# Seven block products in place of eight for 16 of the 22 input tiles of the last projection

## The edit

Of the 22 input tiles, six are multiplied as before. The other sixteen, split into halves of eight tiles (index 1 and 2), with the tokens in two halves and the columns in two halves, are multiplied by seven block products in place of eight (a Strassen form): sums of activation blocks (`q11` to `q22`, token halves) and sums of weight blocks are formed, and the products are combined in the PSUM banks. The weight sums `c21+c22` and `c21+c11` are formed by adding transfers (GpSimd's queue), the other two by VectorE. The activations of the sixteen tiles are kept as one fp32 copy, and split into high and low part only as operands of a block product. A chunk of a block product is four input tiles by 512 columns. The core of the diff:

```diff
+ROW_K, ROW_BLOCK = 6, 8
+ROW_USES = 20
+ROW_A11, ROW_S1, ROW_A12, ROW_S2, ROW_S4, ROW_S3, ROW_A22, ROW_AGAIN = 3, 5, 7, 9, 11, 13, 15, 17
...
+        def row_use(u):
+
+            return 4 * u + 4 if u < ROW_A11 else 12 + 2 * (u - 2) if u < ROW_AGAIN else 44
...
@@ pool: adding transfers @@
+            for dst, c, begun in (([chain[:, h, :] for h in range(2)], c22, s_cr),
+                                  ([raw[:, 1 - h, :] for h in range(2)], c11, s_c3)):
+                for h in range(2):
+                    e.wait_ge(begun[h], 16)
+                    e.dma_start(dst[h], W[c + h:c + h + 1].rearrange("a p c -> (a p) c"),
+                                accum_op=ALU.add).then_inc(s_ca[h], 16)
@@ scalar @@
-            for c in range(2, S_DOWN):
-                prep(c % 2, after_half=True)
...
+            def row_high(u, src):
+                e.wait_ge(s_dm, row_use(u - 2))
+                e.activation(whi[:, u % 2, :], src, ACT.Copy).then_inc(s_whi, whi_out.up())
...
+            row_high_loaded(2)
+            e.wait_ge(s_ts, 1)
+            operand_high(op2h[:], t1_sum)
+            operand_high(op0h[:], q21)
+            row_high_loaded(ROW_A11)
+            row_high_loaded(ROW_A11 + 1)
+            e.wait_ge(s_ca[0], 16)
+            row_high(ROW_S1, chain[:, 0, :])
+            row_copies(ROW_A11, bank_21, row_copy_1)
...
@@ vector @@
-            lo(tile(actl, FT - 1), tD[:], tile(acth, FT - 1))
-            for c in range(2, S_DOWN):
-                prep(c % 2)
...
+            row_low_raw(2)
+            e.wait_ge(s_xt, 2 * TB)
+            e.wait_ge(s_val, val.now())
+            token_sum(t1_sum, q11, q12, ALU.subtract)
+            e.wait_ge(s_ts, 1)
+            token_sum(q11, t1_sum, q22, ALU.add)
+            token_sum(q12, q12, q22, ALU.subtract)
+            row_low_raw(ROW_A11)
+            operand_low(3, op2l, t1_sum, op2h)
+            operand_low(4, op0l, q21, op0h)
+            row_low_raw(ROW_A11 + 1)
+            e.wait_ge(s_ts, 2)
+            token_sum(q21, q21, q11, ALU.subtract)
+            for h in range(2):
+                row_low(ROW_S1 + h, chain[:, h, :])
+                chain_sum(h)
+            operand_low(5, op1l, q11, op1h)
+            row_low_raw(ROW_A12)
+            row_low_raw(ROW_A12 + 1)
+            operand_low(6, op2l, q22, op2h)
...
+            row_low_raw(ROW_AGAIN)
+            row_low_raw(ROW_AGAIN + 1)
+            row_low(ROW_AGAIN + 2, chain[:, 0, :])
+            e.wait_ge(s_gout, 16)
+            e.wait_ge(s_sqv, sqv.next(4))
+            for b, d in ((2, 1), (3, 1), (0, 0), (1, 0)):
+                early_half(b, d)
+            for i in range(2):
+                e.wait_ge(s_dm, 45 + i)
+                z0 = zr[:, 2 + i, 0:T]
+                TT(z0, bank_12[i], row_copy_2[i], ALU.subtract).then_inc(s_dr, 1)
+                e.wait_ge(s_sqv, sqv.next())
+                TT(z0, z0, gout[:, 0:T], ALU.mult).then_inc(s_do, own.up())
+                output_row(2 + i)
+            for i in range(2):
+                e.wait_ge(s_dm, 47 + i)
+                e.wait_ge(s_sqv, sqv.next())
+                TT(zr[:, i, T:], bank_21[i], gout[:, T:], ALU.mult).then_inc(s_do, own.up())
+                output_row(i)
@@ tensor @@
+            for u in range(ROW_A11):
+                e.wait_ge(s_w, w_in.next())
+                for b, d in ((0, 0), (1, 0), (2, 1), (3, 1)):
+                    if u == 0 and b == 2:
+                        turn_x(TB - 1)
+                    part_done(plain_rows(u, b, d, u == 0, u == ROW_A11 - 1))
+            e.wait_ge(s_tok, 2)
+            block_rows(ROW_A11, bank_21, op1h, op1l, True)
...
+            block_rows(ROW_A22, bank_21, op2h, op2l, False, (s_dt, 1))
+            late = ((2, 0), (3, 0), (0, 1), (1, 1))
+            e.wait_ge(s_w, w_in.next())
+            for b, d in late:
+                part_done(plain_rows(ROW_AGAIN, b, d))
+            e.wait_ge(s_w, w_in.next())
+            for n, (b, d) in enumerate(late):
+                plain_rows(ROW_AGAIN + 1, b, d)
+                if n == 0:
+                    e.wait_ge(s_w, w_in.next())
+                part_done(plain_rows(ROW_AGAIN + 2, b, d, last=True))
```

## The program it belongs to

```python
def _conv_gated_mlp(h, w_up, conv_w, conv_b, w_down):
    hid = h @ w_up
    ...
    a, b = jnp.split(hid, 2, axis=-1)
    return (jax.nn.gelu(a) * b) @ w_down
...
        h2 = _rmsnorm(x, g_pre_ffn)
        x = x + _rmsnorm(_conv_gated_mlp(h2, w_up, conv_w, conv_b, w_down), g_post_ffn)
```

## The kernel as it stood

| what | before |
|---|---|
| time, median of 3 runs | 2137.32 us (2137.1 to 2137.57) |
| span of the profiled execution | 2135.9 us |
| PE busy | 2127.5 us (100%) |
| VectorE (DVE) busy | 1648.7 us (77%) |
| ScalarE (ACT) busy | 1073.9 us (50%) |
| chain that ended last | PE 96%, DVE 2%, ACT 1% |

### Its profile

How to read it: one execution, slowest core, us unless ns; L and a number is a source line. 1 busy time by engine, 2 the same in 40 slices (tenths; PEclk the granted TensorE clock), 3 DMA queues, 4 the chain that set the end, 5 groups by cost and what they waited for, 6 DMA issues and landing times.

```text
span 2135.9 us, 32082 instructions
## 1 busy us (share of the span) xinstructions
PE 2127.5 (100%) x12404; PEld 1862.8 (87%) x12404; DVE 1648.7 (77%) x2600; ACT 1073.9 (50%) x1817; POOL 131.4 (6%) x177
## 2 busy tenths in 40 slices
PE   9999999999999999999999999999999999999998
PEld 7888889999888878889999888888888899888887
DVE  7999988888867999988888866655766579888723
ACT  5788555555535687565555444333545344222312
POOL 0010001111010110001110010000000000000000
PEclk9999999999999999999999999999999999999999
DMA  5221247775333211246765323223222231222222
GB/s 195 72 81 63 97 117 174 185 191 149 109 114 111 88 64 62 99 123 177 190 181 141 128 95 137 90 99 116 90 94 84 99 119 60 98 98 98 100 91 76
DMA packets 60034, 243.18 MB, mean 114 GB/s; under 512 B 7376, under 2 KB 8144, under 8 KB 42640
## 3 DMA queue, kind: packets, MB, share of 16 engines
q1 hardware_dynamic: 46960, 218.47, 29.3%
q0 software_dynamic: 12672, 23.07, 6.7%
q10 hardware_dynamic: 288, 0.14, 0.0%
HBM read 235.76 MB, written 2.10 MB: 111 GB/s over the span
## 4 chain that ended last, share of the span: by engine, by line
PE 96%; DVE 2%; ACT 1%; DMA 0%; issue 0%; SPq 0%; DVEq 0%
PE mm L2527 20%; PE mm L2529 20%; PE mm L2528 20%; PE sp L2527 10%; PE sp L2529 10%; PE sp L2528 10%; PE ob L2812 1%; PE sp L2784 1%; PE sp L2799 1%; DVE conv_y L1609 1%; PE ob L2792 0%; PE sp L2801 0%; PE ob L2528 0%; PE ob L2527 0%; PE ob L2529 0%; ACT probs L752 0%
## 5 line engine op out<-in xcount | busy, mean ns | idle before, releaser
L2527 PE MATMUL mm<-in_hi,w_hi 128*128 128x512 f32 (+1 forms) x1536 | 541.0, 352 | 0.7 <-DVE in_lo L1531 0.4
L2529 PE MATMUL mm<-in_hi,w_lo 128*128 128x512 f32 (+1 forms) x1536 | 536.2, 349 | 0.0
L2528 PE MATMUL mm<-in_lo,w_hi 128*128 128x512 f32 (+1 forms) x1536 | 536.2, 349 | 0.0
L1497 DVE TENSOR_TENSOR w_lo<-w_raw,w_hi 128x2048 fp32r<-128x2048 f32 (+1 forms) x111 | 245.1, 2208 | 155.1 <-ACT w_hi L696 146.7
L696 ACT ACTIVATE w_hi<-w_raw 128x2048 fp32r<-128x2048 f32 (+2 forms) x112 | 209.4, 1870 | 291.8 <-PE mm L2529 184.5
L2527 PEld LDWEIGHTS mm<-in_hi,w_hi 128*128 128x128 f32 x1536 | 288.6, 188 | 41.6 <-issue 3.4
L2529 PEld LDWEIGHTS mm<-in_hi,w_lo 128*128 128x128 f32 x1536 | 288.6, 188 | 38.0
L2528 PEld LDWEIGHTS mm<-in_lo,w_hi 128*128 128x128 f32 x1536 | 288.7, 188 | 36.2
L945 ACT ACTIVATE w_hi<-w_raw 128x512 fp32r<-128x512 f32 x206 | 126.7, 626 | 188.7 <-DVE w_raw L1911 88.2
L2527 PE MATMUL sp<-in_hi,w_hi 128*128 128x256 f32 (+1 forms) x544 | 177.4, 326 | 0.0
L2529 PE MATMUL sp<-in_hi,w_lo 128*128 128x256 f32 (+1 forms) x544 | 177.3, 326 | 0.0
(11 more groups left out here) (525 smaller groups left out, 4755.5 us busy)
## 6 DMA issues: line engine op xcount, KB each, us to landing
w_raw<-in_w_dram SPq DMA_DIRECT2D x135, 1024.0 KB, 4.8
w_raw<-in_w_dram SPq DMA_DIRECT2D x85, 512.0 KB, 6.0
w_raw<-in_w_dram POOLq DMA_DIRECT2D x44, 256.0 KB, 4.2
w_third_sum<-in_w_dram SPq DMA_DIRECT2D x44, 256.0 KB, 6.4
w_third_sum<-in_w_dram POOLq DMA_DIRECT2D x44, 256.0 KB, 4.9
w_raw<-in_w_dram SPq DMA_DIRECT2D x8, 768.0 KB, 4.2
x<-in_x_dram SPq DMA_DIRECT2D x8, 256.0 KB, 6.3
out_dram<-z_rows SPq DMA_DIRECT2D x8, 256.0 KB, 2.0
```

Source lines behind the costliest of these rows:

```text
L1497: TT(wlo[:, slot, first:cols], raw[:, slot, first:cols], r32(whi[:, slot, first:cols]), ALU.subtract).then_inc(s_w, w_out.up())
L2527: MM(out, ah, bh, start=first, stop=False, **kw)
L2528: MM(out, ah, bl, start=False, stop=False, **kw)
L2529: return MM(out, al, bh, start=False, stop=last, **kw)
```

## Measured

About level: a run takes 0.37% more time than it did.

The changed kernel takes 2145.35 us (median of 6 runs, 2144.02 to 2146.26) against 2137.29 us before (6 runs): 8.1 us more, ratio 1.0037 with a 95% interval of 1.0026 to 1.0047. The profiled execution has a span of 2144.4 us against 2135.9 us, 8.5 us more.

The account below looks back on a forecast made before the run. TensorE was taken to bound the down projection: 10.9 us saved against about 12.5 us of waits and 1 to 2 us at the end, net about 2 us slower, 2139.5 us, range 2131 to 2147.

Parts of the forecast that it names:

- 48 products fewer, 0.227 us each, 10.9 us: Down projection on TensorE: 480 products instead of 528 at 0.227 us each, saving 10.9 us, all on the path.
- The slack of 1.2 us per chunk and the operations of 1.9 to 2.3 us in it: Down-projection weight chunks: 5.4 us each, 4.2 us preparation, about 1.2 us free; added VectorE and ScalarE operations take 1.9-2.3 us.
- waits of about 5 us at the fourth of the 20 chunk uses: Fourth down-projection chunk: token sum, two operand high parts and the chunk's own parts queue; TensorE waits about 5 us more.
- About 12.5 us of waits in all: TensorE's waits in the down projection, with small signal delays, total about 12.5 us, more than the 10.9 us saved.
- about 1 us nearby, at the third chunk: VectorE ends the last up tile only near 2019 us, so the third chunk's low part is about 1 us late.
- 1.5 us at the fifth chunk: Down projection, the chunk after the fourth: TensorE waits 1.5 us.
- 1 to 2 us more at the end: Kernel end on VectorE: early halves and three more row ends queue with the last sums, adding 1 to 2 us.
- The way to slower, eight more chunks 1.1 us late each: Down projection: eight more chunks each meet one 2.3 us operation, 1.1 us beyond free time; 9 us more, 2148 us.

## Afterwards

### Why the prediction was right or wrong

The main cause of the 8.1 us: TensorE now waits 13.7 us, and loses 4.9 us more to slow products behind the longest waits, against 10.9 us saved; 12.2 of the 13.7 us are waits for weight chunks that are not ready. A chunk is used only half as long as before (5.4 us instead of 10.9), and its high and low part take 4.2 us of that, one after the other. Three things make chunks late: the token sums and operand splits that the block form needs stand in the same two in-order queues, VectorE's and ScalarE's, that prepare the chunks; weights made by adding transfers land late; and the last chunk needs a buffer that has just come free. With all three taken out the kernel took 2130.19 us, 15.2 us less than the changed kernel and 7.5 less than the kernel before (2137.68 us beside it).

How the 15.2 us divide among the three depends on the order. Without the token work alone the kernel took 2141.15 us, 4.2 less; with the second pair of adding transfers out and a third buffer for the last chunk, it took 2138.59 us, 6.8 less, and taking the token work out as well then brought 8.4 us more. So no single one of them is the cause.

The prediction was 2139.5 us, no clear change, with slower somewhat more likely than faster. The time is inside its range, but on its slow side: 0.37% slower, where a change within 0.2% was held most likely (0.43 against 0.33 for slower than that). Its own terms, 10.9 us saved, 12.5 of waits and 1 to 2 at the end, add up to 2139.9 to 2140.9 us, a little more than it states.

- **48 products fewer, 0.227 us each, 10.9 us: right.** With all three causes out, TensorE began its last product 9.1 us earlier than before, and most of the missing 1.8 us is a wait of 1.55 us ahead of the last transposes of x.
- **The slack of 1.2 us per chunk and the operations of 1.9 to 2.3 us in it: right.** It forecast waits of about 5 us at the fourth of the 20 chunk uses, 0.8 and 1.3 at two later ones and 3 near the end; they were 3.98 us at the fourth, 0.80 at the eighth, 1.34 at the 13th and 3.19 at the last. Those at the fourth, eighth and 13th went when the token work was taken out, the last one with a third buffer, which alone brought 4.5 us.
- **About 12.5 us of waits in all: too small, and the step that failed.** Three things were missing in it. First, a wait costs more than its length: behind the three longest ones the products ran 0.42 us apart at a granted clock of 0.50 (1.2 GHz), together 4.9 us. With useless products put into two of the waits, the clock stayed at 1.00 and the kernel took 2143.83 us, 1.5 us less. Second, the adding transfers were not priced at all: one landed 12.2 us after its issue, and TensorE waited 2.88 us for the 15th chunk, made by it; without this pair the kernel took 2142.32 us, 3.0 less. Third, the last transposes now come after two banks instead of four and wait 1.55 us for VectorE to take the last up tile out of its banks; the forecast had put about 1 us nearby, at the third chunk, where none came. No run took this wait away.
- **1.5 us at the fifth chunk: there in part, but hidden.** The slow products before it gave VectorE the time; with the clock held at 1.00 there the wait was 0.98 us.
- **1 to 2 us more at the end: wrong here.** VectorE's last sums began 2.0 us after the last product began, 1.9 us before the change. The wait for the last chunk gave VectorE time to catch up; with that wait gone the distance was 3.2 us, 1.3 more than before.
- **The way to slower, eight more chunks 1.1 us late each: not what happened.** The time rose through three long waits and the slow products behind them.

That the time stayed inside the range is in part luck: the 9.3 us that were missing (1.55, 2.88 and 4.9) were partly offset by 3.5 us forecast at the third, fourth and fifth chunk that did not come, and by the 1 to 2 us at the end.

What stays open: whether the adding transfers are slow by themselves or through the plain loads beside them; no run tried them alone. The other way round is shown: without the second pair the plain loads there took 4.7 and 4.9 us instead of 6.3 and 10.0. That executions of the changed kernel differ by 2.2 us, with the token work or the last chunk's wait out by 5.7 and 5.4 us, and with all three causes out by 1.1 us, was seen and not followed up; the gains of single edits are medians over such spreads.

### What to carry to other kernels

When a change halves the time for which a buffer is used, set the chain that refills it (here 1.92 and 2.29 us, one after the other, in 5.4 us) against that time before counting what is saved, and then walk through the in-order queues for what else stands between its links. A wait of TensorE is to be priced with the slow products behind it: here 10.1 us in the three longest waits brought 4.9 us more. And where several causes stand in a row, take them out together as well as one by one: the token work was worth 4.2 us alone and 8.4 us once the two others were out.

### What the runs showed of the hardware

In the changed kernel the granted clock fell to 0.50 behind waits of 2.88, 3.19 and 3.98 us and stayed there for some 7 or 8 products, 12 in the run without the second pair of adding transfers; behind waits of 0.80, 1.34 and 1.55 us, and behind one of 2.05 us in the run with a third buffer, no product was slow. A stream of useless products in the wait kept it at 1.00. Two 1 MB adding transfers issued from GpSimd took 12.2 us in the median from issue to landing while plain 1 MB loads ran beside them, and these took 6.3 and 10.0 us; without the adding transfers they took 4.7 and 4.9 us.
